# Smaller rows for the cache shift copies, placed earlier, and sample value products dealt out between projection and output steps

## The chip, the core and the metric

The kernel runs on one core of one Trainium2 chip. Its engines are TensorE (PE, with weight loads shown apart as PEld), VectorE (DVE), ScalarE (ACT), GpSimd (POOL) and SyncE (SP); the last three also issue DMAs, each through a queue of its own. The metric is the device time of one execution in microseconds, lower is better. Everything is float32.

## What is computed

A two-layer decoder trunk over 256 prompt tokens and 32 sample tokens (8 sequences of 4). Per layer, from the reference:

```python
xn = rms(x, g_mix)
q, k, v, zb, gb, u, vc = _mixer_front(xn, w_in, ...)          # one input projection
ya = attention over 3 groups (window, dilation), 2 heads each; samples also read the KV caches
yb = gb * _conv3(zz, conv_w)                                  # gated convolution
yc = u * (W_s vc + b)                                         # chunked gating
h  = x + concat([ya, yb, yc]) @ w_out
y  = h + _peer(rms(h, g_ffn), ...)                            # top-16 of 16384 experts, 8 heads
...
return o, lse, kv_all[:, -lb:]                                # sample caches, shifted by 4 rows
```

The shifted caches are outputs: per layer and sequence, rows 4 and up of caches of 128, 512 and 2048 rows are copied to rows 0 and up of the output (the four new rows are written apart). A row is 1 KB.

## The kernel before

Each engine has one hand-written instruction stream; semaphores order them. A layer has a front (projections, attention, convolution, gating, output projection, about 240 us) and an expert stage (product-key routing, then 266 columns of gathered expert rows, about 800 us).

**Weights.** SP loads weight chunks into two slots of `wring` (`load_w`, L382): a chunk goes into a slot when the chunk two before it has been used (semaphores `in_ps` for the 12 input chunks, `h_ps` for the four `w_out` chunks of two output blocks each, then `qf_ps`). `w_loaded` tells TensorE that one has landed.

**Transfers on the other queues.** GpSimd (L447 to L510) loads, in the order of its program, the keys of four sequences ahead (`load_k`), the query rows of two sequences ahead, broadcast to 128 partitions (`load_q`), and the values (`load_v`); a new query load follows each `key_dots` of VectorE (semaphore `kq_done`), with a cache load behind it; the values of sequences 0 to 2 are loaded behind the fourth. ScalarE issues the cache shifts: `shift(l, b)` (L634) makes three copies from DRAM to DRAM for sequence b, each written as 16 rows; eight calls stand between other steps of ScalarE's stream, the first behind the norm of the sample gate rows (L730), the last behind the fourth `h_square` (L765).

**The front on TensorE** (L1363 on). Outputs of the input projection run in the order of `OUTS` over three PSUM banks; each is eight steps (k) of 128 x 128 weights against 288 tokens (`out`, L1214). Between them stand logits, transposed probabilities, values and gating (`mix`). Behind `mix` come `gb0`, the values of the first token tile, `gb1`; then TensorE waits for `kq_summed` (all eight `key_dots` of VectorE, L1118), transposes the old logits (L1421), waits for the sample probabilities (`prob_done`), transposes them (L1426), multiplies the new values (L1432) and runs the sample value products (L1437 to L1441): per sequence one product of 8 columns for the near group and eight of 2 columns, each with 128 x 128 cache values as weights. `pv_done` lets VectorE add the parts (L1136, `yas_done`). Then the output projection: eight blocks j of eight steps, in banks j % 3, with a mean-of-squares product two blocks behind (L1459); VectorE adds the residual (L1141), ScalarE squares (`h_square`).

**The sample softmax.** VectorE runs `key_dots` 0 to 7 between other steps, signals `kq_summed`, then `mixed` (gating times u), reads the old logits from PSUM (L1123), takes the maxima (`softmax_max`), runs the convolution (`conv_taps`, `conv_keep`) and then `softmax_share`, which waits for ScalarE's exponentials (`exps(l, 2, ...)`, L755). `exps` stands in ScalarE's stream behind the copy of `gb1`.

## Time and profile before

| | |
|---|---|
| median of 3 runs | 2112.83 us (2112.02 to 2112.85) |
| the profiled execution | 2118.35 us |
| its span, first to last instruction | 2116.6 us |
| busy share: PE, DVE, ACT, POOL | 81%, 55%, 28%, 32% |
| front of layer 1 in the span | about 1080 to 1320 us |
| DMA, mean over the span | 351 GB/s |

The rows below come from one profiled execution of the program. A timeline row tells start and duration in microseconds, the engine, the line of the kernel, the operation, out<-in, shapes, how many instructions are merged, and in brackets how long the engine had been idle and what ended that. A float32 product appears as two instructions (MATMUL) with two weight loads (LDWEIGHTS). PEclk is the granted clock of TensorE as a share of 2.4 GHz.

### The profile page before, as it was taken

To read this page: it belongs to the slowest core of one execution; us is meant where nothing else is said; L and a number is where in the kernel's file an instruction comes from. 1 tells how busy PE (TensorE), PEld (TensorE's weight loads), DVE (VectorE), ACT (ScalarE), POOL (GpSimd) and SP (SyncE) were. 2 spreads that over 40 slices of the span, in tenths; PEclk is the share of its full clock that TensorE was granted. 3 is DMA by queue.
4 is the path that set the end of the run, shared out by engine and by line. 5 is a ranking of instruction groups with operands and counts; after the bars stand their busy time and mean duration, and the time that the engine had idled before them with its cause. 6 is when DMAs were issued, how large, how long until landed. Compare 5 with 4: busy or idle time off the path is not lost.

```text
span 2116.6 us, 16784 instructions
## 1 busy us (share of the span) xinstructions
PE 1705.4 (81%) x5096; PEld 885.0 (42%) x5096; DVE 1159.9 (55%) x2743; ACT 587.5 (28%) x1820; POOL 685.6 (32%) x686
## 2 busy tenths in 40 slices
PE   7985998977878878777789679998778877787776
PEld 4664876433333323222245466753333333332321
DVE  2453045677776776454526321557776757744444
ACT  1231013223333333222322201133333333322222
POOL 3012002544444544433300020134444443443331
PEclk9996799989889999999999759998998998999999
DMA  5598237999999999999948953679999999999997
GB/s 197 193 385 311 93 118 300 401 420 421 420 420 420 420 420 421 420 421 421 420 153 311 367 167 132 244 279 421 420 420 421 420 421 420 420 421 420 420 421 288
DMA packets 104562, 742.24 MB, mean 351 GB/s; under 512 B 14859, under 2 KB 15958, under 8 KB 23704
## 3 DMA queue, kind: packets, MB, share of 16 engines
q0 software_dynamic: 92480, 640.11, 73.9%
...
q10 hardware_dynamic: 1792, 43.85, 5.5%
...
## 4 chain that ended last, share of the span: by engine, by line
DMA 48%; PE 33%; DVE 11%; ACT 3%; issue 2%; DVEq 1%; another core or an unknown queue 1%; ACTq 1%; POOL 0%; SPq 0%; POOLq 0%
DMA arena<-peer_uv,idx 22%; PE bank L1359 13%; DMA wring<-peer_uv,idx 8%; DMA qf<-peer_uv,idx 6%; DMA yt<-peer_uv,idx 5%; PE bank L1331 5%; PE bank L1229 4%; PE bank L1455 3%; DVE arena L1065 3%; PE bank L1441 3%; PE bank L1224 3%; DMA scores<-qrows 2%; DMA wring<-w_col 2%; DMA wring<-peer_wq 1%
## 5 line engine op out<-in xcount | busy, mean ns | idle before, releaser
L1359 PE MATMUL bank<-arena,diag 128*128 128x512 f32 (+1 forms) x1472 | 725.6, 643 | 206.1 <-ACT diag L676 206.1
L523 POOL DMA_INDIRECT arena<-peer_uv,idx x368 | 393.5, 1069 | 756.7 <-PE bank L1359 511.6
L1065 DVE SCALAR_TENSOR_TENSOR arena<-arena,xn 128x1024 f32<-128x1024 f32 x368 | 445.7, 1225 | 343.3 <-DMA arena<-peer_uv,idx 341.7
L1359 PEld LDWEIGHTS bank<-arena,diag 128*128 128x128 f32 (+1 forms) x1472 | 275.7, 194 | 640.1 <-issue 328.8
L668 ACT ACTIVATE act<-hid 128x2 f32<-128x2 f32 x288 | 58.6, 203 | 936.2 <-DVE arena L1065 593.3
L1359 PE MATMUL bank<-qf,diag 128*128 128x512 f32 (+1 forms) x336 | 169.5, 643 | 48.4 <-ACT diag L676 48.3
L676 ACT ACTIVATE diag<-ident,weight 128x128 f32<-128x128 f32 (+1 forms) x576 | 194.7, 385 | 21.2 <-issue 1.7
L1359 PE MATMUL bank<-wring,diag 128*128 128x512 f32 x320 | 155.8, 626 | 37.6 <-ACT diag L676 37.6
L1229 PE MATMUL bank<-xt,wring 128*128 128x288 f32 x512 | 142.6, 438 | 46.7 <-DVE yt L959 27.7
L1065 DVE SCALAR_TENSOR_TENSOR qf<-qf,xn 128x1024 f32<-128x1024 f32 x84 | 102.2, 1224 | 79.4 <-DMA qf<-peer_uv,idx 79.1
L671 ACT ACTIVATE weight<-act,gate 128x1 f32<-128x1 f32 x576 | 138.4, 287 | 20.2 <-issue 0.4
L1331 PE MATMUL bank<-xt,wring 128*128 128x288 f32 x512 | 132.8, 422 | 11.5 <-DVE xt L1146 7.5
L1065 DVE SCALAR_TENSOR_TENSOR wring<-wring,xn 128x1024 f32<-128x1024 f32 x80 | 97.4, 1225 | 79.7 <-DMA wring<-peer_uv,idx 79.2
L1229 PEld LDWEIGHTS bank<-xt,wring 128*128 128x128 f32 x512 | 103.7, 206 | 80.2 <-issue 30.3
L523 POOL DMA_INDIRECT qf<-peer_uv,idx x84 | 94.7, 1127 | 130.7 <-PE bank L1359 121.7
L523 POOL DMA_INDIRECT wring<-peer_uv,idx x80 | 89.6, 1120 | 146.0 <-PE bank L1359 89.4
L1359 PEld LDWEIGHTS bank<-qf,diag 128*128 128x128 f32 (+1 forms) x336 | 62.0, 191 | 147.7 <-ACT diag L676 74.3
L1331 PEld LDWEIGHTS bank<-xt,wring 128*128 128x128 f32 x512 | 100.7, 198 | 41.0 <-issue 8.3
L1359 PEld LDWEIGHTS bank<-wring,diag 128*128 128x128 f32 x320 | 61.9, 200 | 127.4 <-issue 68.0
L1359 PE MATMUL bank<-yt,diag 128*128 128x512 f32 (+1 forms) x176 | 88.4, 627 | 8.3 <-ACT diag L676 8.3
L1065 DVE SCALAR_TENSOR_TENSOR yt<-yt,xn 128x1024 f32<-128x1024 f32 x44 | 53.9, 1224 | 37.2 <-DMA yt<-peer_uv,idx 37.2
L1224 PE MATMUL bank<-wring,xt 128*128 128x352 f32 (+1 forms) x192 | 64.2, 495 | 10.8 <-DMA wring<-w_tok 5.6
...
## 6 DMA issues: line engine op xcount, KB each, us to landing
...
wring<-w_col SPq DMA_DIRECT2D x16, 1024.0 KB, 6.6
wring<-peer_wq SPq DMA_DIRECT2D x16, 1024.0 KB, 5.6
qf<-cache_rows POOLq DMA_DIRECT2D x24, 576.0 KB, 7.7
...
wring<-w_out SPq DMA_DIRECT2D x8, 1024.0 KB, 11.3
...
scores<-qrows POOLq DMA_DIRECT2D x8, 768.0 KB, 14.5
```

What stands on the lines that cost most here:

```text
L523: pool.indirect_dma_start(out=ring[j], out_offset=None, in_=io["peer_uv"], in_offset=bass.IndirectOffsetOnAxis(ap=idx[:, n:n + 1], axis=0) ...
L668: a.activation(act[:, c0:c1], hid[:, c0:c1], ACT.Gelu_apprx_tanh)
L671: a.activation(weight[:, n:n + 1], act[:, n:n + 1], ACT.Copy, scale=gate[:, n:n + 1])
L676: a.activation(diag[:, n % 16, 0:w], mask, ACT.Copy, scale=weight[:, n:n + 1]).then_inc(diag_done, 1)
L1065: last = v.scalar_tensor_tensor(out=ring[j][:, 0:D], in0=ring[j][:, 0:D], scalar=1.0, in1=xn[:, i, :], op0=ALU.mult, op1=ALU.mult, accum_o ...
L1224: last = pe.matmul(b[0:ROWS[i], 0:TOK_W], xt[:, k, cols_of(i)], w[:, k, :], start=(k == 0), stop=(k == KCH - 1))
L1229: last = pe.matmul(b[:, 0:TOKENS], w[:, k, j * P:(j + 1) * P], xt[:, k, :], start=(k == 0), stop=(k == KCH - 1))
L1331: last = pe.matmul(bank[2 * (chunk % 2) + j][:, 0:TOKENS], w[:, k, j * P:j * P + P], xt[:, k, :], start=(k == 0), stop=(k == KCH - 1))
L1359: last = pe.matmul(bank[b0 + half][0:r, :], diag[:, n % 16, 0:r], ring[SLOT_OF[n]][:, D + 512 * half:D + 512 * half + 512], start=False, s ...
L1441: last = pe.matmul(pv_sum[:, g, :, n], vc[b][:, 4 * (g - 1) + t, :], pts[:, 2 * g:2 * g + 2, n], start=True, stop=True)
L1455: last = pe.matmul(bank[j % 3][:, 0:TOKENS], w[:, k, (j % 2) * P:(j % 2 + 1) * P], yt[:, k, :], start=(k == 0), stop=(k == KCH - 1))
```

## The change

The shift copies are written as 16, 64 and 256 rows (about 8 KB each) and their eight calls stand earlier in ScalarE's stream, from the copy of A1 on. On TensorE the old logits are transposed ahead of `gb0`, behind the wait for `kq_summed`. `gb1` is cut into single steps: two ahead of the new values, the other six each with one step of `sample_values` (one token: two products, with the 8-column product of its sequence at the first token). Steps k = 6, 7, 5, 3, 4 of the first four output blocks follow, each with one more sample value; steps 0 to 2 of these blocks stand behind `yas_done`, the other four blocks whole behind them. Output blocks use four banks (`h_bank`). On VectorE the old logits come ahead of `mixed` and the convolution behind `softmax_share`; on ScalarE the copy of `gb1` stands behind the softmax and the values of the samples, so that `exps` follows the copy of `gb0`, shift 5 and `ya_copy`.

```diff
@@ -41,6 +41,8 @@
 
 OUTS = ("A0", "A1", "B0", "B1", "q0", "q1", "q2", "k0", "k1", "k2", "AS", "BS", "xb0", "gc0", "xb1", "gc1",
         "T1", "T2", "u1", "u2", "mx0", "mx1", "gb0", "gb1")
+PV_ORDER = (0, 1, 2, 4, 5, 6, 7, 3)
+OPEN_OUT = 4
 BY_DVE = ("gc0", "gc1", "T2", "mx0", "mx1")
 BY_ACT = tuple(n for n in OUTS if n not in BY_DVE or n == "T2")
 CHUNKS = (("A", ("A0", "A1")), ("B", ("B0", "B1")), (0, ("q0", "q1")), (1, ("q2", "k0")), (2, ("k1", "k2")),
@@ -299,6 +301,7 @@
         pnew_sum = bank[7][:, 0:NG * NS].rearrange("p (g n) -> p g n", g=NG)
         pv_sum = bank[3][:, 0:NG * NS * 2].rearrange("p (g h n) -> p g h n", g=NG, h=2)
         ms_of = (3, 4, 5, 3, 4, 5)
+        h_bank = (0, 1, 2, 4, 0, 1, 2, 4)
         score_bank = (6, 7, 6, 7, 0, 1, 2, 3, 6)
         skew = nc.dram_tensor("skew", (HEADS, P, PITCH), F32, kind="Internal").ap()
         qrows = nc.dram_tensor("qrows", (NS, AW), F32, kind="Internal").ap()
@@ -633,11 +636,11 @@
 
             def shift(l, b):
 
-                for (win, _), src, dst in zip(GROUPS, ("cache_a_kv_w128", "cache_a_kv_w512", "cache_a_kv_w2048"),
-                                              ("kvs128", "kvs512", "kvs2048")):
+                for (win, _), src, dst, rows in zip(GROUPS, ("cache_a_kv_w128", "cache_a_kv_w512", "cache_a_kv_w2048"),
+                                                    ("kvs128", "kvs512", "kvs2048"), (16, 64, 256)):
                     s_ = io[src].rearrange("l b r k h d -> l b (r k h d)")[l, b, NT * 256:win * 256]
                     d_ = io[dst].rearrange("l b r k h d -> l b (r k h d)")[l, b, 0:(win - NT) * 256]
-                    a.dma_start(d_.rearrange("(q n) -> q n", q=16), s_.rearrange("(q n) -> q n", q=16)).then_inc(shift_out, 16)
+                    a.dma_start(d_.rearrange("(q n) -> q n", q=rows), s_.rearrange("(q n) -> q n", q=rows)).then_inc(shift_out, 16)
 
             def h_square(l, j):
 
@@ -705,10 +708,12 @@
                     xs_copy(l, 2)
                     tok_out(l, "A1")
                     norm_root(l, 2)
+                shift(l, 0)
                 tok_out(l, "B0")
                 tok_out(l, "B1")
                 cv_squares(l, (0, 1))
                 cv_sqrt(l, 1, (0, 1))
+                shift(l, 1)
                 qk_out(l, 0)
                 qk_out(l, 1)
                 qk_out(l, 2)
@@ -727,14 +732,13 @@
                 tok_out(l, "BS")
                 cv_squares(l, (2,))
                 cv_sqrt(l, 2, (2,))
-                shift(l, 0)
                 col_out(l, "xb0", xbt[:, 0, :])
                 a.wait_ge(row_ps, 2 * l + 2)
                 a.activation(kvn[:, 0, :], bank[6][0:NS, 0:AW], ACT.Copy).then_inc(row_copied, 1)
-                shift(l, 1)
+                shift(l, 2)
                 exps(l, 0, 2 * P, P, lgp[:, 1])
                 col_out(l, "xb1", xbt[:, 1, :])
-                shift(l, 2)
+                shift(l, 3)
                 a.wait_ge(in_ps, len(OUTS) * l + OUTS.index("T1") + 1)
                 a.activation(xbt[0:64, 2, :], out_bank("T1")[0:64, 0:TOKENS], ACT.Copy)
                 a.activation(gu[64:128, 0, :], out_bank("T1")[64:128, 0:TOKENS], ACT.Gelu_apprx_tanh).then_inc(took_a, 1)
@@ -742,26 +746,25 @@
                 prob_copy(l, 0, 1)
                 a.wait_ge(in_ps, len(OUTS) * l + OUTS.index("T2") + 1)
                 a.activation(gt[0:64, 2, :], out_bank("T2")[64:128, 0:TOKENS], ACT.Copy).then_inc(took_a, 1)
-                shift(l, 3)
                 col_out(l, "u1", gu[:, 1, :], ACT.Gelu_apprx_tanh)
+                shift(l, 4)
                 ya_copy(l, 0, 1)
                 col_out(l, "u2", gu[:, 2, :], ACT.Gelu_apprx_tanh)
                 prob_copy(l, 1, 0)
-                shift(l, 4)
                 col_out(l, "gb0", gt[:, 0, :])
+                shift(l, 5)
                 ya_copy(l, 1, 0)
-                col_out(l, "gb1", gt[:, 1, :])
-                shift(l, 5)
                 exps(l, 2, P + NS, NS, lgs)
-                shift(l, 6)
                 a.wait_ge(probt_ps, 3 * l + 3)
                 a.activation(pts[:, :, :], pts_ps, ACT.Copy)
                 a.activation(pte[0:NS, :, :], pte_ps[0:NS], ACT.Copy).then_inc(probt_done, 1)
                 a.wait_ge(pnew_ps, l + 1)
                 a.activation(pnew[:, :, :], pnew_sum, ACT.Copy).then_inc(pnew_done, 1)
+                col_out(l, "gb1", gt[:, 1, :])
+                shift(l, 6)
                 for j in range(KCH):
                     h_square(l, j)
-                    if j == 3:
+                    if j == 0:
                         shift(l, 7)
                 a.wait_ge(hms_ps, l + 1)
                 a.activation(rs[:, :], bank[3][:, 0:TOKENS], ACT.Sqrt, bias=eps[:, 0:1]).then_inc(hroot_done, 1)
@@ -1114,18 +1117,18 @@
                 key_dots(l, 6)
                 key_dots(l, 7)
                 v.drain().then_inc(kq_summed, 1)
-                v.wait_ge(in_ps, len(OUTS) * l + OUTS.index("mx1") + 1)
-                v.wait_ge(took_a, by_act(l, "u2"))
-                for i in range(TILES):
-                    mixed(l, i)
                 v.wait_ge(logit_ps, 4 * l + 4)
                 for j in range(2):
                     v.scalar_tensor_tensor(out=lgs[0:NS, 3 * j:3 * j + 3, 0:P], in0=old_ps[j],
                                            scalar=SCALE, in1=sbias[:, 3 * j:3 * j + 3, 0:P], op0=ALU.mult, op1=ALU.add)
                 softmax_max(l, 2, P + NS, NS, lgs)
+                v.wait_ge(in_ps, len(OUTS) * l + OUTS.index("mx1") + 1)
+                v.wait_ge(took_a, by_act(l, "u2"))
+                for i in range(TILES):
+                    mixed(l, i)
+                softmax_share(l, 2, P + NS, NS, lgs)
                 conv_taps(l)
                 conv_keep(l)
-                softmax_share(l, 2, P + NS, NS, lgs)
                 v.wait_ge(took_a, by_act(l, "gb1"))
                 v.tensor_tensor(yt[:, 3:5, :], acc[:, 0:2, :], gt[:, 0:2, :], ALU.mult)
                 v.tensor_tensor(yt[0:64, 5, :], acc[0:64, 2, :], gt[0:64, 2, :], ALU.mult).then_inc(yb_done, 1)
@@ -1138,7 +1141,7 @@
 
                 for j in range(KCH):
                     v.wait_ge(h_ps, 8 * l + j + 1)
-                    v.tensor_tensor(xr[:, j, :], bank[j % 3][:, 0:TOKENS], xr[:, j, :], ALU.add).then_inc(h_done, 1)
+                    v.tensor_tensor(xr[:, j, :], bank[h_bank[j]][:, 0:TOKENS], xr[:, j, :], ALU.add).then_inc(h_done, 1)
                 v.wait_ge(hroot_done, l + 1)
                 v.reciprocal(rs[:, :], rs[:, :])
                 v.drain()
@@ -1211,23 +1214,25 @@
                     if old in BY_DVE:
                         pe.wait_ge(took_d, by_dve(l, old))
 
-            def out(l, name):
+            def out(l, name, ks=range(KCH)):
 
                 c = CHUNK_OF[name]
-                pe.wait_ge(w_loaded[c % 2], 16 * (N_W // 2 * l + c // 2 + 1))
-                bank_free(l, name)
+                if 0 in ks:
+                    pe.wait_ge(w_loaded[c % 2], 16 * (N_W // 2 * l + c // 2 + 1))
+                    bank_free(l, name)
                 b = out_bank(name)
                 if name[0] in "AB":
                     i = 2 if name[1] == "S" else int(name[1])
                     w = wring[:, c % 2, 0:KCH * TOK_W].rearrange("p (k n) -> p k n", k=KCH)
-                    for k in range(KCH):
+                    for k in ks:
                         last = pe.matmul(b[0:ROWS[i], 0:TOK_W], xt[:, k, cols_of(i)], w[:, k, :], start=(k == 0), stop=(k == KCH - 1))
                 else:
                     j = CHUNKS[c][1].index(name)
                     w = wring[:, c % 2, 0:KCH * PAIR].rearrange("p (k n) -> p k n", k=KCH)
-                    for k in range(KCH):
+                    for k in ks:
                         last = pe.matmul(b[:, 0:TOKENS], w[:, k, j * P:(j + 1) * P], xt[:, k, :], start=(k == 0), stop=(k == KCH - 1))
-                last.then_inc(in_ps, 1)
+                if KCH - 1 in ks:
+                    last.then_inc(in_ps, 1)
 
             def qk_mean(l, j):
 
@@ -1303,6 +1308,26 @@
                         last = pe.matmul(o[rows, :], tok[0:r, i, AW + h * HD:AW + h * HD + HD], wt, start=False, stop=True)
                 if i != 1:
                     last.then_inc(in_ps, 1)
+
+            def sample_values(l, m):
+
+                b, t = PV_ORDER[m // NT], m % NT
+                if t == 0:
+                    pe.wait_ge(v_in[b], 16 * (l + 1))
+                    r = slice(b * NT, b * NT + NT)
+                    pe.matmul(pv_sum[:, 0, :, r], vc[b][:, 8, :], pts[:, 0:2, r], start=True, stop=True)
+                n = b * NT + t
+                for g in (1, 2):
+                    last = pe.matmul(pv_sum[:, g, :, n], vc[b][:, 4 * (g - 1) + t, :], pts[:, 2 * g:2 * g + 2, n], start=True, stop=True)
+                if m == NB * NT - 1:
+                    last.then_inc(pv_done, 1)
+
+            def out_rows(l, j, k, first, last):
+
+                c = N_IN + j // 2
+                w = wring[:, c % 2, 0:KCH * PAIR].rearrange("p (k n) -> p k n", k=KCH)
+                pe.wait_ge(w_loaded[c % 2], 16 * (N_W // 2 * l + c // 2 + 1))
+                return pe.matmul(bank[h_bank[j]][:, 0:TOKENS], w[:, k, (j % 2) * P:(j % 2 + 1) * P], yt[:, k, :], start=first, stop=last)
 
             def score(l, p):
                 o = bank[score_bank[p]]
@@ -1412,47 +1437,50 @@
                 mix(l, 0)
                 mix(l, 1)
                 mix(l, 2)
-                out(l, "gb0")
-                values(l, 1, 0)
-                out(l, "gb1")
-
                 pe.wait_ge(kq_summed, l + 1)
+                pe.wait_ge(probt_done, 3 * l + 2)
                 for h in range(HEADS):
                     last = pe.transpose(old_ps[h // 3][:, h % 3, :], lgt[:, h, :], ident)
                 last.then_inc(logit_ps, 1)
+                out(l, "gb0")
+                values(l, 1, 0)
                 pe.wait_ge(prob_done, 3 * l + 3)
                 pe.wait_ge(ya_done, 2 * l + 1)
                 for h in range(HEADS):
                     pe.transpose(pts_ps[:, h, :], lgs[0:NS, h, 0:P], ident[0:NS, 0:NS])
                     last = pe.transpose(pte_ps[0:NS, h, :], lgs[0:NS, h, P:P + NS], ident[0:NS, 0:NS])
                 last.then_inc(probt_ps, 1)
+                out(l, "gb1", (0, 1))
                 pe.wait_ge(probt_done, 3 * l + 3)
                 for h in range(HEADS):
                     r = slice(64 * (h % 2), 64 * (h % 2) + 64)
                     last = pe.matmul(pnew_sum[r, h // 2, :], kvn[:, 1, h * HD:h * HD + HD], pte[0:NS, h, :], start=True, stop=True)
                 last.then_inc(pnew_ps, 1)
-                for b in range(NB):
-                    pe.wait_ge(v_in[b], 16 * (l + 1))
-                    r = slice(b * NT, b * NT + NT)
-                    last = pe.matmul(pv_sum[:, 0, :, r], vc[b][:, 8, :], pts[:, 0:2, r], start=True, stop=True)
-                    for t in range(NT):
-                        for g in (1, 2):
-                            n = b * NT + t
-                            last = pe.matmul(pv_sum[:, g, :, n], vc[b][:, 4 * (g - 1) + t, :], pts[:, 2 * g:2 * g + 2, n], start=True, stop=True)
-                last.then_inc(pv_done, 1)
-
+                for m in range(6):
+                    out(l, "gb1", (2 + m,))
+                    sample_values(l, m)
                 pe.wait_ge(ya_done, 2 * l + 2)
-                pe.wait_ge(yb_done, l + 1)
                 pe.wait_ge(took_d, by_dve(l, "mx1"))
+                m = 6
+                for j in range(OPEN_OUT):
+                    for k in (6, 7, 5, 3, 4):
+                        if k == 5 and j == 0:
+                            pe.wait_ge(yb_done, l + 1)
+                        out_rows(l, j, k, k == 6, False)
+                        if m < NB * NT:
+                            sample_values(l, m)
+                            m += 1
+                for m in range(m, NB * NT):
+                    sample_values(l, m)
                 pe.wait_ge(yas_done, l + 1)
                 for j in range(KCH):
-                    c = N_IN + j // 2
-                    w = wring[:, c % 2, 0:KCH * PAIR].rearrange("p (k n) -> p k n", k=KCH)
-                    pe.wait_ge(w_loaded[c % 2], 16 * (N_W // 2 * l + c // 2 + 1))
-                    if j >= 3:
-                        pe.wait_ge(h_done, 8 * l + j - 2)
-                    for k in range(KCH):
-                        last = pe.matmul(bank[j % 3][:, 0:TOKENS], w[:, k, (j % 2) * P:(j % 2 + 1) * P], yt[:, k, :], start=(k == 0), stop=(k == KCH - 1))
+                    if j < OPEN_OUT:
+                        for k in range(3):
+                            last = out_rows(l, j, k, False, k == 2)
+                    else:
+                        pe.wait_ge(h_done, 8 * l + j - 3)
+                        for k in range(KCH):
+                            last = out_rows(l, j, k, k == 0, k == KCH - 1)
                     last.then_inc(h_ps, 1)
                     if j >= 2:
                         pe.wait_ge(hsq_done, 8 * l + j - 1)
```

## Rows read from the trace of the kernel before

**Rows 1.** Windows: stretch, length, busy time of each engine (instructions), clock, DMA, GB/s
```profile
1130.00:1200.00 70.00, 57.88 (x285) 39.20 (x284) 39.79 (x58) 21.65 (x52) 7.83 (x15) 0.89 0.98 378
1240.70:1271.50 30.80, 30.80 (x146) 30.79 (x144) 0.00 (x0) 0.25 (x1) 0.00 (x0) 0.50 0.18 52
1276.60:1290.00 13.40, 13.40 (x57) 10.51 (x56) 1.37 (x3) 1.33 (x3) 0.00 (x0) 1.00 0.22 79
1443.90:1450.60 6.70, 5.69 (x7) 2.52 (x8) 4.46 (x8) 2.61 (x10) 0.93 (x1) 0.50 1.01 419
850.00:1000.00 150.00, 112.39 (x257) 43.83 (x256) 72.76 (x118) 41.01 (x150) 56.81 (x58) 1.00 1.01 420
```

**Rows 2.** DMA: shift queue (packets, MB, share); issues with KB each, median landing
```profile
q10 hardware_dynamic: 1792, 43.85, 5.5%
...
qf<-cache_rows POOLq DMA_DIRECT2D x24, 576.0 KB, 7.7
...
wring<-w_out SPq DMA_DIRECT2D x8, 1024.0 KB, 11.3
...
scores<-qrows POOLq DMA_DIRECT2D x8, 768.0 KB, 14.5
```

**Rows 3.** Timeline of layer 1's front, from the small logits to `gb1`
```profile
1160.69 1.26 PE L1266 MATMUL bank<-arena 64*128 64x128 f32 x12
...
1170.57 5.93 PE L1229 MATMUL bank<-xt,wring 128*128 128x288 f32 x16 [8.62 <-DMA wring<-w_col]
...
1184.77 1.21 DVE L874 TENSOR_TENSOR cand<-scores,qf 128x1024 f32<-128x1024 f32 x1
...
1186.87 0.53 POOL L457 DMA_DIRECT2D scores<-qrows  x1 [15.07 <-DVE cand L876]
...
1212.04 1.23 DVE L874 TENSOR_TENSOR cand<-scores,qf 128x1024 f32<-128x1024 f32 x1 [19.80 <-DMA scores<-qrows]
...
1220.64 6.48 PE L1229 MATMUL bank<-xt,wring 128*128 128x288 f32 x16 [13.77 <-DVE yt L959]
```

**Rows 4.** VectorE's signal that all key dots are summed, both layers
```profile
L1118 DVEq EVENT_SEMAPHORE  x2: 21/21/21, 183.0 to 1219.7; - x2
```

**Rows 5.** Timeline of layer 0, `key_dots(6)`
```profile
175.35 1.22 DVE L874 TENSOR_TENSOR cand<-scores,qf 128x1024 f32<-128x1024 f32 x1 [20.36 <-DMA scores<-qrows]
```

**Rows 6.** Timeline of layer 1, the first query load and its first use
```profile
1125.70 0.55 POOL L457 DMA_DIRECT2D scores<-qrows  x1 [1.59 <-DMA qrows<-diag]
...
1130.50 1.23 DVE L874 TENSOR_TENSOR cand<-scores,qf 128x1024 f32<-128x1024 f32 x1 [0.40 <-DMA scores<-qrows]
```

**Rows 7.** Timeline of layer 1, sample softmax to the first sample value product
```profile
1227.16 2.01 ACTq L640 DMA_DIRECT2D kvs<-cache_a_kv_w  x3
1229.20 1.28 ACT L612 ACT_TABLE_LOAD   x1 [1.64 <-issue]
...
1233.02 0.19 ACT L614 ACTIVATION_READ_ACCUMULATOR arena<-arena,nmax 32x1 f32 x1
...
1236.03 0.15 DVE L908 TENSOR_TENSOR part<-esum,share 32x6 f32<-32x6 f32 x1
...
1236.92 1.15 DVE L918 TENSOR_TENSOR arena<-arena,part 32x960 f32<-32x960 f32 x1
...
1240.69 0.59 PE L1437 MATMUL bank<-arena 128*128 128x8 f32 x2
```

**Rows 8.** Chain that ended last, layer 1: start, duration, what (instructions)
```profile
1241.29 3.40 PE bank L1441 x16
...
1272.46 13.93 PE bank L1455 x48
...
1304.34 3.89 PE bank L1455 x16
```

**Rows 9.** Instructions of the output projection, ns min/median/max, first and last start
```profile
L1455 PE MATMUL bank<-yt,wring x256: 406/406/818, 235.3 to 1307.8; 128*128 128x288 f32 x128
```

**Rows 10.** Landing of the third `w_out` pair, layer 1, issued at 1282.5
```profile
DMA to landing us min/median/max: 4.8/4.8/4.8
```

## The prediction

> **What bounds the kernel now.** I read the windows first (clock and DMA rate of the stages), then the timeline of the second layer's front (1080 to 1310 us), then the DMA issues. The two expert stages are long stretches at a steady DMA rate, 420 GB/s [rows 1]; the change leaves them alone, so whatever a front saves or loses passes to the span, once per layer. All times below are from the one profiled execution: span 2116.6 us, that execution 2118.35 us, median of the runs 2112.83 us. I carry differences over to the median.
>
> Two things in the front matter. First, transfers. One `shift` call moves 43.85 MB / 16 = 2.74 MB, in packets of 24 KB on average [rows 2], while a weight row has 8 KB. While shifts run, the weights of T1 come late: TensorE, free at 1160.69 + 1.26 = 1161.95, waits 8.6 us until 1170.57. The query rows of `key_dots(6)`, issued at 1186.87, are first used at 1212.04, after VectorE has idled 19.8 us [rows 3]; layer 0 shows the same wait, 20.4 us [rows 5]. An earlier pair of the same loads, with no shift running, was issued at 1125.70 and used at 1130.50, 4.8 us later [rows 6]. The end of the key dots, which I call T, is 1219.7 [rows 4]; from it hang the old logits, the sample softmax, the sample values and the output projection.
>
> Second, TensorE's clock. The sample value products run from 1240.70 to 1271.5 at a granted clock of 0.50 throughout, that is at 1.2 GHz, and weight loads fill that stretch; the output projection behind it runs at 1.00, that is 2.4 GHz [rows 1].
>
> **The change, step by step (layer 1).**
>
> *Smaller rows, earlier shifts.* Shifts 0 and 1 move to about 1092 and 1104, where nothing waits for a transfer. The T1 weights, issued at 1151.33, then share with one shift only: 1.05 MB at half of 378 to 420 GB/s [rows 1] is 5.0 to 5.6 us, and some 2 us of latency still end before 1161.95. I take the whole 8.6 us; T1 also runs at full clock, 3.9 us for 16 instructions [rows 8] instead of 5.9 [rows 3]. So all that follows comes 10.6 us earlier, and the load of query rows 6 is issued at 1176.3 instead of 1186.87.
>
> When do query rows 6 and 7 land? I count what the queues carry from 1160 on: two shifts 5.48 MB, four query loads 3.15 MB, six cache loads 3.54 MB, three weight loads 3.15 MB, together 15.3 MB (sizes [rows 2]). The rate lies between the 378 GB/s of this stretch and the 420 of the expert stage [rows 1]; at the middle, 0.40 MB per us, it takes 38.3 us, to 1198.3. One `key_dots` follows, 3.85 us (two take 1219.7 - 1212.04 = 7.7 us) [rows 3, 4]: **T moves from 1219.7 to 1202.1, a gain of 17.6 us**. Ends: landing after 4.8 us as in [rows 6] gives 1176.3 + 4.8 + 7.7 = 1188.8, a gain of 30.9; after the 25.2 us of [rows 3], 1209.2, a gain of 10.5. I take the byte count, since the queues stay full in this stretch (0.98 [rows 1]).
>
> In sentences apart: the Trainium skill, "DMA: Bandwidth & Descriptors", section "Queues, rings and completion order", says that each DMA engine goes round its queues packet by packet, and that a packet usually holds several descriptors. The late landing in [rows 3] agrees with the first. By the second, rows of 8 KB could be gathered into packets as large as before, the gain would be the low end, and the time that of the slower rival below.
>
> *More rows per copy.* ScalarE's queue issues the three copies of a shift in 2.01 us [rows 7]. I take no more for 336 rows than for 48, and 1 us per shift as the upper end. Behind shift 1 only the copies of q0 wait, about 1 us, covered by q1 and q2 on TensorE.
>
> *From T to the first sample value.* Before, 1240.69 - 1219.7 = 21.0 us [rows 4, 7]. After, TensorE runs the old-logit transposes and then `gb0`, which stood ahead of the wait. The block behind such a wait, at 1220.64, takes 6.5 us because the clock starts low [rows 3], so gb0 ends near T + 7.4. ScalarE then has in this order the gb0 copy 0.4, shift 5 2.0, the `ya` copy 0.5, the table load 1.3 and the exponentials 2.7 (1230.5 to 1233.2); VectorE's `softmax_share` follows with 2.0 (1236.03 to 1238.07) [rows 7]. `exps` now stands behind gb0's copy and shift 5 in ScalarE's queue, and that eats what moving the convolution taps behind the softmax gives. Probabilities stand at T + 16.7; the transposes, their copy, the first two steps of gb1 (hidden by that copy) and the new values end at **T + 20.8 against T + 21.0**. `mixed` and the convolution run on VectorE meanwhile; yb is ready near T + 35 and first used near T + 36, a thin cover: what it is late by, TensorE waits.
>
> *The dealt-out stretch.* It holds 26 big products (six of gb1, 20 of the output) with 26 sample values between them, then six values alone. TensorE has stood for some 8 us while ScalarE and VectorE work, so it enters at 0.50, as before, where the same wait was followed by 0.50 for all 30.8 us [rows 1]. Does the mixture lift it? A stretch of the expert stage that began at 0.50 stayed there for 6.7 us though TensorE was busy 5.69 of them, while another held 1.00 for 150 us with 112.39 busy [rows 1]: the level there is the level that stays. I take 0.50. A big product lasts 2 x 0.243 us at full clock (3.89 for 16 instructions [rows 8]) and twice that, 0.97, at half ([rows 9]: 406 and 818 ns). A sample value is four weight loads of 0.2125 us (3.40 for 16 [rows 8]); one hides under the big product ahead of it, but the next big product's own load then lies open, so 0.85 remain. A step is 1.82 us, 26 are 47.3; seven near-group products at 0.45 (30.8 / 8 - 3.40) 3.2; the last six values 5.5. Sum 56.0: T + 76.8. VectorE's addition, 0.9 (1271.5 to 1272.46 [rows 1, 8]): T + 77.7.
>
> *The rest of the output.* Twelve products and two mean products at 0.485 are 6.8, plus the 2.3 us by which the first three blocks exceed 3 x 3.89 while the clock rises [rows 8]: T + 86.8. **A new wait:** the third pair of w_out columns is loaded once two blocks are done (T + 82.7) and needed when four are, 4 us later; before, two whole blocks lay between. Such a load alone lands in 4.8 us [rows 10]; with shift 7 issued beside it I take 7, a stall of 2.9, to T + 89.7. Four blocks with their means, 4 x 4.37 = 17.5: **T + 107.2**. Before, the last block ended at 1304.34 + 3.89 = 1308.2 = T + 88.5 [rows 8]. The stretch loses 18.7 us: 12.6 for 26 big products at half clock, some 3 for gb1's six steps, which ran within a wait before, 2.9 for the weights. Ends: three or five open loads per step instead of four, 5.5 us less or more; no stall 2.9 less; a landing of 11.3 us [rows 2] 4.3 more.
>
> **Sum per layer:** -17.6 + 18.7 = +1.1; layer 0 shows the same waits, so +2 us: 2112.8 + 2 = **2115 us**. Two large terms cancel.
>
> **The rivals.**
> *Full clock in the dealt-out stretch.* A step is then 0.485 + 4 x 0.107 = 0.91, the stretch ends near T + 49 and, with the same weight stall, the output at T + 77.3: 11.2 us gained per layer instead of 18.7 lost, 2112.8 - 2 x (17.6 + 11.2) = 2055. For it: 1.00, once there, stays at partial load [rows 1]. Against it: the 8 us wait right ahead. The Trainium skill, "TensorE: Matmul & The Clock Gate", section "Why this matters for your kernels", advises against gaps between bursts, because an idle TensorE falls back to half rate; the 0.50 behind the wait in [rows 1] agrees, and by it the time is that of the forecast.
> *Query rows served sooner.* GpSimd's queue gets through ahead of shift 4: T near 1195, a gain of 24.7, and 2115 - 14 = 2101. For it: 4.8 us in [rows 6].
> *Slower: the query rows still land late.* A key load and three value loads stand ahead of query rows 6 in GpSimd's one queue, and shift 4 runs beside them. If these rows land more than 18 us after issue (1202.1 - 7.7 - 1176.3), T is later than I say; at 25.2 us the gain is 10.5 and the time 2115 + 14 = 2129. It is also the case in which smaller rows don't do what they say.
>
> **How the numbers follow.** Forecast 0.40, with its own range of 2105 to 2125 (some 3 us of error per term and layer); rows sooner 0.28; rows late 0.24; full clock 0.08. About 0.2%, 4 us, is what a measurement of this kernel can tell from no change. Of the forecast I put 0.12 faster, 0.17 the same, 0.11 slower; rows sooner and rows late are on their sides but for 0.02 each. Faster 0.46, same 0.21, slower 0.33. The range, 2090 to 2132, leaves out the full clock, the far part of rows sooner and little above.
>
> **What would show each step.** T1's products follow the logits without a wait for w_col; query rows 6 land 12 to 18 us after issue; the key dots end some 17 us earlier against the front's start; the granted clock in the dealt-out stretch is 0.50 and big products there last 0.8 us instead of 0.4; TensorE waits for w_out ahead of the fifth block. I am wrong if that stretch shows 1.00, or if T gains less than 10 or more than 25 us.

## The result, and the profile after

The changed kernel takes 2139.70 us (median of 4 runs, 2137.48 to 2142.50) against 2112.43 us for the kernel before beside it: ratio 1.0126, 95% interval 1.0114 to 1.0138. It is 27 us **slower**; the forecast was 2115, with a range that ended at 2132. The profiled execution of the changed kernel lasted 2137.79 us (span 2136.1). That of before lay 6 us above its median, so the two profiles differ by less than the medians do.

I use three marks in each layer's front: its start (the first product of `A0`), T (the end of the last key dot; the prediction takes the signal behind it, 0.2 us later) and the end of the last output block. In layer 1 of the changed kernel the front starts at 1090.34, T is 1218.75 and the output ends at 1330.60.

First the windows of layer 1 (stretch, length, busy time of PE, PEld, DVE, ACT and POOL with instructions, granted clock, DMA share, GB/s), to be laid beside [rows 1]:

```profile
1160.00:1219.00 59.00, 41.78 (x223) 30.90 (x222) 33.18 (x47) 16.08 (x42) 6.79 (x13) 0.83 0.93 353
1170.80:1214.50 43.70, 30.87 (x172) 22.65 (x170) 22.65 (x32) 12.51 (x32) 6.26 (x12) 0.82 0.95 365
1219.00:1240.00 21.00, 13.31 (x69) 9.69 (x68) 11.35 (x39) 5.65 (x19) 9.42 (x17) 0.66 0.67 226
1240.00:1288.00 48.00, 48.00 (x165) 40.83 (x164) 1.12 (x2) 0.41 (x1) 1.11 (x2) 0.50 0.22 80
1288.00:1294.00 6.00, 5.87 (x28) 5.78 (x28) 0.02 (x1) 0.00 (x0) 0.00 (x0) 0.50 0.00 0
1294.00:1331.00 37.00, 27.64 (x101) 21.06 (x102) 4.05 (x10) 3.10 (x7) 0.00 (x0) 0.86 0.43 160
```

The second line is a part of the first, from 1160 in the old front's time to the landing of query rows 7. The dealt-out stretch (fourth and fifth line) stands at 0.50 from end to end, though TensorE is busy in 48.00 of 48 us, and the DMA engines are busy 0.22 and 0.00 of it. The last line has idle time on TensorE: 27.64 busy of 37.

Then the shift queue on the page (packets, MB, share of 16 engines' span), against the first line of [rows 2]:

```profile
q10 hardware_dynamic: 1792, 43.85, 5.6%
```

The diff asks for seven times as many rows (336 per shift instead of 48). The queue shows **the same 1792 packets as before**. In the packed traces of both kernels 768 of these have 4 bytes; the data moves in 1024, of 7,936, 32,512 and 65,408 bytes. So the data packets averaged 43 KB before the change already, not the 24 KB of the prediction, which divided by all 1792.

The timeline ahead of T (start, duration, engine, line, what; in brackets the idle time before it and what ended it), to be read beside [rows 3, 4]:

```profile
1172.07 1.26 PE L1271 MATMUL bank<-arena 64*128 64x128 f32 x12
1173.56 2.69 PE L1233 MATMUL bank<-xt,wring 128*128 128x288 f32 x10 [0.22 <-DMA wring<-w_col]
...
1186.85 6.65 PE L1233 MATMUL bank<-xt,wring 128*128 128x288 f32 x16 [3.95 <-DMA wring<-w_col]
...
1188.84 0.53 POOL L460 DMA_DIRECT2D scores<-qrows  x1 [5.64 <-DVE cand L879]
...
1196.18 0.53 POOL L460 DMA_DIRECT2D xn<-qrows  x1 [6.30 <-DVE cand L879]
...
1211.27 1.23 DVE L877 TENSOR_TENSOR cand<-scores,qf 128x1024 f32<-128x1024 f32 x1 [13.54 <-DMA scores<-qrows]
...
1217.00 1.75 DVE L881 TENSOR_REDUCE arena<-cand 128x24 f32<-128x1536 f32 x1
```

T1's wait for `w_col` is 0.22 us (1.11 in layer 0), where it was 8.6; a later chunk is now waited for 3.95 us (3.22), where it was 0.58 (1.14). Query rows 6 are used 22.4 us after their issue, where 12 to 18 were forecast. Query rows 7, issued at 1196.18, land 18.3 us later, at 1214.5, just before VectorE takes them at 1215.08.

The dealt-out stretch and what follows it:

```profile
1233.93 0.31 PE L1450 MATMUL bank<-ident,arena 32*128 32x32 f32 x1 [7.69 <-DVE arena L921]
...
1240.29 1.31 PE L1233 MATMUL bank<-xt,wring 128*128 128x288 f32 x2
1241.39 0.85 PE L1321 MATMUL bank<-arena 128*128 128x2 f32 x4
1242.10 1.31 PE L1233 MATMUL bank<-xt,wring 128*128 128x288 f32 x2
...
1298.34 1.80 ACTq L643 DMA_DIRECT2D kvs<-cache_a_kv_w  x3
...
1299.33 3.72 SPq L397 DMA_DIRECT2D wring<-w_out  x2
...
1311.99 5.52 PE L1330 MATMUL bank<-yt,wring 128*128 128x288 f32 x16 [8.81 <-DMA wring<-w_out]
...
1326.56 4.04 PE L1330 MATMUL bank<-yt,wring 128*128 128x288 f32 x16
```

Ahead of the stretch TensorE stands still for 7.69 us, until the sample probabilities are there. A step (one big product, one sample value) takes 1242.10 - 1240.29 = 1.81 us. Shift 7 is issued 1 us ahead of the third `w_out` pair; TensorE waits 8.81 us for that pair, and the block behind the wait takes 5.52 us instead of 4.04, because the clock has fallen meanwhile (0.74 over 1312 to 1317.4, 1.00 over 1317.8 to 1331).

### The profile page after: what moved, and what is told of

It is laid out like the page before. It is cut to its first block, busy times and chain, and to the rows that moved or that the text cites. A ratio compares the mean times of both kernels' runs of the same rounds, so it can differ in the third digit from the quotient of the medians.

```text
span 2136.1 us, 16786 instructions
## 1 busy us (share of the span) xinstructions
PE 1721.7 (81%) x5096; PEld 895.3 (42%) x5096; DVE 1160.8 (54%) x2743; ACT 587.7 (28%) x1820; POOL 682.0 (32%) x686
## 3 DMA queue, kind: packets, MB, share of 16 engines
q10 hardware_dynamic: 1792, 43.85, 5.6%
## 4 chain that ended last, share of the span: by engine, by line
DMA 48%; PE 34%; DVE 10%; ACT 3%; issue 2%; DVEq 1%; POOL 1%; ACTq 1%; SPq 0%; POOLq 0%
DMA arena<-peer_uv,idx 22%; PE bank L1384 11%; DMA wring<-peer_uv,idx 8%; DMA qf<-peer_uv,idx 6%; PE bank L1356 6%; DMA yt<-peer_uv,idx 5%; PE bank L1330 4%; PE bank L1233 4%; DMA scores<-qrows 3%; DVE arena L1068 3%; PE bank L1228 2%; PE bank L1321 2%; DMA wring<-w_col 2%; DMA wring<-w_out 1%; DVE wring L1068 1%
## 5 line engine op out<-in xcount | busy, mean ns | idle before, releaser
L1384 PE MATMUL bank<-arena,diag 128*128 128x512 f32 (+1 forms) x1472 | 718.8, 638 | 210.0 <-ACT diag L679 209.9
L526 POOL DMA_INDIRECT qf<-peer_uv,idx x84 | 90.4, 1076 | 133.3 <-PE bank L1384 123.8
L526 POOL DMA_INDIRECT wring<-peer_uv,idx x80 | 85.4, 1067 | 139.7 <-PE bank L1384 91.6
L1330 PE MATMUL bank<-yt,wring 128*128 128x288 f32 x256 | 105.4, 554 | 19.0 <-DMA wring<-w_out 17.6
```

The source lines that it names most:

```text
L526: pool.indirect_dma_start(out=ring[j], out_offset=None, in_=io["peer_uv"], in_offset=bass.IndirectOffsetOnAxis(ap=idx[:, n:n + 1], axis=0) ...
L1330: return pe.matmul(bank[h_bank[j]][:, 0:TOKENS], w[:, k, (j % 2) * P:(j % 2 + 1) * P], yt[:, k, :], start=first, stop=last)
L1384: last = pe.matmul(bank[b0 + half][0:r, :], diag[:, n % 16, 0:r], ring[SLOT_OF[n]][:, D + 512 * half:D + 512 * half + 512], start=False, s ...
```

## The experiments

The table has all runs. "To T" is from the front's start to T, "to the end" from T to the end of the output, both for layers 0 / 1, read from the timelines. The last column is the median time; the kernel before lay between 2111.4 and 2113.9 beside them.

| kernel | to T | to the end | sum | us |
|---|---|---|---|---|
| before | 139.6 / 140.0 | 87.9 / 88.7 | 227.5 / 228.7 | 2112.4 |
| changed | 128.0 / 128.5 | 113.7 / 111.8 | 241.7 / 240.3 | 2139.7 |
| e1_place | 126.3 / 127.2 | 92.2 / 94.4 | 218.5 / 221.6 | 2096.9 |
| e2_deal | 139.7 / 139.5 | 104.2 / 102.7 | 243.9 / 242.3 | 2144.8 |
| e3_rows | 152.3 / 148.3 | 111.3 / 115.0 | 263.6 / 263.3 | 2179.8 |
| e4_shift7 | 128.4 / 128.7 | 104.1 / 102.4 | 232.6 / 231.1 | 2120.2 |
| e5_warm | 127.0 / 126.9 | 75.0 / 77.0 | 202.0 / 203.9 | 2064.5 |
| e6_early7 | 129.0 / 128.4 | 89.6 / 87.6 | 218.6 / 216.0 | 2089.4 |
| e7_late4 | 116.8 / 118.9 | 89.1 / 91.0 | 206.0 / 209.9 | 2070.1 |
| e8_late6 | 116.6 / 117.2 | 95.3 / 95.0 | 211.9 / 212.1 | 2077.8 |
| e9_both | 118.7 / 119.1 | 96.5 / 95.0 | 215.2 / 214.0 | 2089.2 |
| e10_rows2 | 235.2 / 232.9 | 209.6 / 210.6 | 444.8 / 443.5 | 2546.9 |
| e11_mend | 119.1 / 118.6 | 74.8 / 76.4 | 193.9 / 195.0 | 2046.1 |
| e12_exp | 118.8 / 117.9 | 91.5 / 88.5 | 210.3 / 206.4 | 2075.5 |
| e13_rows16 | 138.6 / 139.8 | 114.6 / 115.7 | 253.2 / 255.5 | 2162.1 |
| e14_best | 128.8 / 131.5 | 92.9 / 91.9 | 221.7 / 223.3 | 2105.5 |

The two sums explain the times: for the changed kernel they grow by 14.2 + 11.6 = 25.8 us and the median by 27.3; for each other run the two agree within 6 us. Little outside the fronts matters here.

**Which part loses: the places of the copies, or the dealing out?** e1 has the calls of `shift` where the change puts them and nothing else; e2 is the changed kernel with those calls back. For instance, in e1:

```diff
+                shift(l, 0)
                 tok_out(l, "B0")
...
-                    if j == 3:
+                    if j == 0:
                         shift(l, 7)
```

> The kernel before with one part of the change alone: the eight shift calls stand where the change puts them among ScalarE's steps; the order on TensorE and VectorE, and the rows, stay as before. Theory (the earlier copies pay, the dealt-out products lose): the key dots end 11 to 12 us earlier per layer against the front's start, the output behind them moves along, and the time is 2112 - 2 x 11.5 = 2089, 2085 to 2100. Rival (the earlier copies only move the collision, so that the loss of the changed kernel has its root in them): no gain at the end of the output, 2108 or more.

> The changed kernel with the eight shift calls back at the places they had before: the dealing out alone. Theory (from the end of the key dots to the end of the output it costs 23.4 us a layer, of which the late w_out pair is about 7 and goes here, since shift 7 is issued later than that load): 2112 + 2 x 16.4 = 2145, 2138 to 2155. Rival (the dealing out costs little, and the moved copies make the loss): under 2125.

e1: 2096.9 us, ratio 0.9928 (0.9905 to 0.9951). T comes 13 us earlier, but 4 to 6 us of that are lost behind it. e2: 2144.8, ratio 1.0150 (1.0133 to 1.0167): nothing gained ahead of T, 14 to 16 us lost behind it. So the places pay and the dealing out loses. The two do not add up to the changed kernel: 2112.4 - 17.0 + 30.9 = 2126, 13 us less than measured. The next two runs find these.

**Shift 7 beside the third w_out pair.** e4 is the changed kernel, e6 is e1, both with:

```diff
                 shift(l, 6)
+                shift(l, 7)
...
-                    if j == 0:
-                        shift(l, 7)
```

> The changed kernel with shift 7 right behind shift 6, in a stretch in which the queues stood empty, instead of beside the load of the third w_out pair. Theory (that load's 12.5 us are the copy's doing): it lands in some 5 us, TensorE waits 1 to 2 us instead of 8.8, the block behind it keeps its full clock (2 us), and the time is 2139.7 - 2 x 9 = 2121, 2116 to 2127. Rival (the load is late for another reason, its own issue or the fourth pair): landing over 9 us, time within 5 us of 2139.7.

> The kernel before with the earlier shift copies alone, and with shift 7 right behind shift 6. No dealing out. Theory (the third w_out pair, which landed after 11.4 and 12.8 us with shift 7 beside it, lands in 5): from the end of the key dots to the end of the output 88 us again instead of 92.2 and 94.4, time 2097 - 10 = 2087, 2082 to 2092. Rival (the 4 to 6 us belong to something else in that stretch): 2092 or more.

e4: 2120.2 us, e6: 2089.4 (ratio 0.9880, 0.9864 to 0.9896), both as the theory had it. The issue of the third pair, with the fourth 3 us behind it, in the DMA view of the changed kernel and of e4 (KB each, median us to landing):

```profile
wring<-w_out SPq DMA_DIRECT2D x2, 1024.0 KB, 12.4
```

```profile
wring<-w_out SPq DMA_DIRECT2D x2, 1024.0 KB, 4.8
```

TensorE's wait for it, in the waits view of e4 (total, times, longest us), against 8.8 in the changed kernel:

```profile
PE bank L1329 <- DMA wring<-w_out: 1.1, 1, 1.1
```

So 19.5 us of the changed kernel's time (2139.7 - 2120.2) are one copy in the wrong place. In e1 the same copy cost 7.5 (2096.9 - 2089.4), since two whole blocks lie there between the load's issue and its use. The difference, 12 us, is nearly all of the 13 that e1 and e2 lacked to add up.

**The clock in the dealt-out stretch.** e5 is e4 with idle products in two waits of TensorE:

```diff
                 values(l, 1, 0)
+                w = wring[:, CHUNK_OF["gb1"] % 2, 0:KCH * PAIR].rearrange("p (k n) -> p k n", k=KCH)
+                for k in range(15):
+                    pe.matmul(bank[4][:, 0:TOKENS], w[:, 0, P:2 * P], xt[:, 0, :], start=True, stop=True)
                 pe.wait_ge(prob_done, 3 * l + 3)
...
                 out(l, "gb1", (0, 1))
+                for k in range(2):
+                    pe.matmul(bank[4][:, 0:TOKENS], w[:, 0, P:2 * P], xt[:, 0, :], start=True, stop=True)
                 pe.wait_ge(probt_done, 3 * l + 3)
```

> The changed kernel with shift 7 right behind shift 6 and with idle work added: 15 products into bank 4, whose results nobody reads, while TensorE waits for the sample probabilities, and 2 more while it waits for their transposes to be copied. Nothing else differs. It puts the level ahead of the dealt-out stretch at 1.00. Theory (the level that is there when the mixture starts is the level that stays): the granted clock is 1.00 through the stretch, a step lasts 0.9 us instead of 1.82, the stretch 28 instead of 54.7, and the time is 2120 - 2 x 25 = 2070, 2060 to 2080. Rival (the mixture itself cannot hold the level): the clock falls to 0.50 early in the stretch and the time is 2112 to 2122.

e5: **2064.5 us**, ratio 0.9780 (0.9759 to 0.9800), with work added. Windows and timeline of layer 1:

```profile
1179.00:1199.00 20.00, 19.77 (x101) 14.51 (x102) 9.97 (x31) 5.64 (x19) 9.22 (x16) 0.86 0.73 240
1199.00:1226.00 27.00, 27.00 (x183) 24.38 (x183) 2.50 (x11) 0.41 (x1) 1.31 (x2) 0.99 0.71 244
```

```profile
1199.34 0.73 PE L1232 MATMUL bank<-xt,wring 128*128 128x288 f32 x2
1199.91 0.50 PE L1320 MATMUL bank<-arena 128*128 128x2 f32 x4
1200.27 0.73 PE L1232 MATMUL bank<-xt,wring 128*128 128x288 f32 x2
```

The wait for the sample probabilities in the waits view of e5 (total, times, longest us), against 7.69 in the changed kernel:

```profile
PE bank L1452 <- DVE arena L920: 0.2, 1, 0.2
```

The same mixture runs at 2.4 GHz, a step in 0.93 us instead of 1.81, and the level holds for 27 us; in e4 it stands at 0.50 over 1233 to 1288. So it is the wait ahead of the stretch, not the mixture, that cost 56 us in two layers (2120.2 - 2064.5). The Trainium skill, "TensorE: Matmul & The Clock Gate", section "Why this matters for your kernels", advises against idle gaps between bursts; the pair e4 and e5 agrees, with 0.50 and 0.99 behind the same wait, once idle and once filled.

**What makes the query rows late.** e7 is e6 with shifts 4 and 5 taken from their places and put with 6 and 7 behind ScalarE's copy of the new sample values; e8 moves shifts 2 and 3 there too.

```diff
                 a.activation(pnew[:, :, :], pnew_sum, ACT.Copy).then_inc(pnew_done, 1)
+                shift(l, 4)
+                shift(l, 5)
                 shift(l, 6)
                 shift(l, 7)
```

> As the last, and shifts 4 to 7 all behind ScalarE's copy of the new sample values, some 23 us after the key dots: none of them runs beside query rows 6 and 7 any more. Theory (the copies beside them make these rows late): rows 6 land in 12 to 16 us instead of 20.6, the key dots end 5 to 7 us earlier, 2087 - 12 = 2075, 2068 to 2082. Rival (the queue order on GpSimd and the cache loads make them late): landing over 19 us, 2084 or more.

> As the last, and shifts 2 and 3 there too, so that six copies, 16.4 MB or 39 us at 420 GB/s, lie between some 23 and 62 us after the key dots, and only two ahead of them. Theory (bytes ahead of the key dots set their end): 5.5 MB less there, 13 us at 420 GB/s, of which some 9 to 13 come off a layer as far as TensorE's own work ahead lets them, 2075 - 22 = 2053, 2045 to 2066. Rival (TensorE or VectorE bounds that stretch by then): within 8 us of the last. Slower than the last if the copies reach the third w_out pair.

e7: 2070.1 us, ratio 0.9798 (0.9781 to 0.9814). The landing of query rows 6, layer 1, in the DMA views of e6 and then e7:

```profile
scores<-qrows POOLq DMA_DIRECT2D x1, 768.0 KB, 21.8
```

```profile
scores<-qrows POOLq DMA_DIRECT2D x1, 768.0 KB, 11.2
```

The landing is 10.6 us shorter and T comes 9.5 to 12.2 us earlier, with the same order in GpSimd's queue. e8: 2077.8 us; "2045 to 2066" was wrong. T does not move further (116.6 / 117.2), and the third pair lands late again (14.9 and 14.0 us after its issue), as the last sentence of the expectation feared. The timeline of VectorE in e8 says why T stays:

```profile
1155.88 0.17 DVE L926 TENSOR_TENSOR arena<-bank,arena 64x32 f32<-64x32 f32 x1
1155.97 1.21 DVE L873 TENSOR_TENSOR cand<-scores,qf 128x1024 f32<-128x1024 f32 x1
...
1169.21 1.22 DVE L873 TENSOR_TENSOR cand<-scores,qf 128x1024 f32<-128x1024 f32 x1 [5.76 <-DMA scores<-qrows]
```

`key_dots(4)` follows VectorE's softmax without a wait, so its rows are there early and VectorE's own order decides when the buffer for rows 6 comes free. No copy runs beside rows 6 there, and they still take 7.9 and 11.0 us (layers 0 and 1) against the 4.8 of [rows 6]: the other loads cost something too.

**Both gains together.** e9 is e5 with the same move of shifts 4 and 5; 6 and 7 stay behind the copy of gb1.

> The kernel with the dealing out and the idle products that hold TensorE's clock, and with shifts 4 and 5 behind ScalarE's copy of the new sample values (6 and 7 follow as they stood): nothing runs beside query rows 6 and 7 but loads. Theory (the two gains are in different stretches, one ahead of the end of the key dots and one behind it, and add up): key dots 10 us a layer earlier, rows 6 landing in 11 to 13 us, the output 75 to 77 us behind the key dots, 2064.5 - 20 = 2045, 2038 to 2052. Rival (11 MB of copies within the dealt-out stretch, now 28 us long, reach the third w_out pair or the transposed products): 2055 or more, with that load landing after more than 8 us.

e9: 2089.2 us, slower than e5. The theory fell and the rival was right, though with another load: the *second* w_out pair landed 19.1 and 18.6 us after issue. TensorE's timeline in layer 1:

```profile
1217.54 0.73 PE L1329 MATMUL bank<-yt,wring 128*128 128x288 f32 x2
1218.11 0.50 PE L1320 MATMUL bank<-arena,qf 128*128 128x2 f32 x4
1227.17 1.33 PE L1329 MATMUL bank<-yt,wring 128*128 128x288 f32 x2 [8.56 <-DMA wring<-w_out]
...
1229.43 1.31 PE L1329 MATMUL bank<-yt,wring 128*128 128x288 f32 x2
```

The wait is 8.56 us, and all steps behind it take twice as long (granted clock 1.00 over 1200 to 1218.5, 0.50 over 1227.2 to 1252): the level lost in the wait does not come back in the mixture. e11 puts the two at the end of the key dots, and e12, shown against e11, also moves the exponentials:

```diff
+                a.wait_ge(kq_summed, l + 1)
+                shift(l, 4)
+                shift(l, 5)
                 col_out(l, "gb0", gt[:, 0, :])
```

```diff
                 shift(l, 5)
+                exps(l, 2, P + NS, NS, lgs)
                 col_out(l, "gb0", gt[:, 0, :])
                 ya_copy(l, 1, 0)
-                exps(l, 2, P + NS, NS, lgs)
```

The idle products ahead of the probabilities are 11 in e11 and 4 in e12.

> The dealing out with the idle products (11 here), and shifts 4 and 5 issued as soon as the key dots have ended, so that they are through before the second w_out pair is loaded; shifts 6 and 7 behind the copy of gb1. Theory (in the last run but one the second pair, 19 us late beside shifts 4 and 5, broke the dealt-out stretch and with it the clock; ahead of that load the copies harm nothing): the pair lands in 5 to 8 us, the clock is 1.00 through the stretch, the output ends 74 to 77 us behind the key dots, and these come 9 us earlier than without the move, 2064.5 - 18 = 2046, 2036 to 2054. Rival (the copies now delay the value rows or that pair all the same): output later than 82 us behind the key dots, 2060 or more.

> As the last, with the sample exponentials ahead of gb0's copy on ScalarE and 4 idle products. Theory (the change put the exponentials behind gb0's copy, for which TensorE needs some 6 us after the key dots; their maximum is ready 4.2 us after the key dots): first sample value some 3 to 4 us earlier, time 6 to 8 us below the last. Rival (TensorE's gb0 and the key dots' own value products bound that stretch, or the clock is lost with fewer idle products): within 3 us of the last, or above it.

e11: **2046.1 us**, ratio 0.9687 (0.9669 to 0.9705), the best of this study: 67 us below the kernel before and 94 below the changed one. Its dealt-out stretch in layer 1:

```profile
1182.00:1211.00 29.00, 28.96 (x199) 26.15 (x196) 3.33 (x13) 0.67 (x2) 1.31 (x2) 0.99 0.71 247
```

e12: 2075.5 us. The first sample value did come 3.0 and 4.6 us earlier, but the second pair was then issued earlier too (20 us behind T instead of 23 to 24), some 3 us before the large copy of shift 5 had landed (in e11 that copy landed about when the pair was issued or 1 us ahead), and it landed after 18.4 and 15.6 us instead of 6.9 and 4.9. TensorE waited for it, and the clock was gone (1.00 over 1201 to 1206, 0.50 over 1212 to 1240; so four idle products held it up to the wait):

```profile
PE bank L1330 <- DMA wring<-w_out: 6.5, 2, 5.5
```

That shift 5's tail is what the pair met is read from these times; no run tells it from the six copies issued beside the pair, which e11 has as well.

**Rows that really have 8 KB.** In e3 neighbours in the list of rows lie 128 KB apart; in e10 the outer dimension is 2 (even and odd rows); in e13 even and odd rows are two copies, so that neighbours lie 16 KB apart and each copy has many rows to spread. e14 is e11 with the copies of e13.

```diff
-                    a.dma_start(d_.rearrange("(q n) -> q n", q=rows), s_.rearrange("(q n) -> q n", q=rows)).then_inc(shift_out, 16)
+                    a.dma_start(d_.rearrange("(a q n) -> q a n", q=16, a=rows // 16), s_.rearrange("(a q n) -> q a n", q=16, a=rows // 16)).then_inc(shift_out, 16)
```

For the two larger windows, e10 and then e13:

```diff
...
+                        d_, s_ = (x.rearrange("(q b n) -> b q n", b=2, q=rows // 2) for x in (d_, s_))
+                    a.dma_start(d_, s_).then_inc(shift_out, 16)
```

```diff
+                    for odd in range(2):
+                        d2, s2 = (x.rearrange("(q b n) -> b q n", b=2, q=rows // 2)[odd] for x in (d_, s_))
+                        a.dma_start(d2, s2).then_inc(shift_out, 16)
```

> The changed kernel; the rows of a copy are taken in an order in which neighbours in the list are not neighbours in memory, so that they stay 8 KB. Same bytes. Theory (the copies still move in 64 KB packets in the changed kernel, and a loader beside them waits for each): q10 shows some 6100 packets instead of 1792, query rows 6 land 12 to 18 us after issue instead of 22, the third w_out pair 7 us instead of 12.5, and the time is 2139.7 - 2 x (6 + 5) = 2118, 2110 to 2128. Rival 1 (bytes decide, not packets): packets many, landings and time as in the changed kernel, 2136 to 2143. Rival 2 (many small packets cost rate or issue time): over 2145, ScalarE's issue of a shift clearly above 2.0 us.

> The changed kernel, with the 8 KB rows of the two larger copies taken as all even rows and then all odd rows: as many small packets as in the run with 16 rows between neighbours, but neighbours in the list are only 16 KB apart in memory. Theory (the packet of 8 KB itself is served at a lower rate than one of 64 KB): q10 some 6100 packets, its time again 7 to 8% of 16 engines' span, time 2170 to 2190. Rival (it was the long stride that made those packets slow): the time of q10 back near 5.6%, landings shorter than in the changed kernel, 2136 or less.

> The changed kernel, with the two larger copies of each shift issued as two copies each, one of the even and one of the odd rows of 8 KB: the rows can't be merged, neighbours are 16 KB apart, and each copy has 32 or 128 rows to spread over the engines. Two more issues per shift, some 1.2 us of ScalarE's queue. Theory (small packets let the loads through, and the long stride was what spoilt the first run with such rows): q10 about 6100 packets at 5 to 6% of 16 engines' span, query rows 6 land 12 to 18 us after issue instead of 22, the third w_out pair in under 10 us, time 2115 to 2130. Rival 1 (many small packets on all engines are slow whatever their stride): q10 over 7%, 2160 or more. Rival 2 (bytes alone count): landings and time as in the changed kernel, 2134 to 2146.

> The fastest kernel so far (dealing out, idle products, shifts 4 and 5 at the end of the key dots), with the copies issued as in the last run. Theory (small packets let the loads through): shifts 2 and 3 are all that runs ahead of the key dots there, so 2 to 4 us a layer, 2038 to 2043. Rival 1 (slow packets): the copies last longer and reach the second w_out pair, the clock falls in the dealt-out stretch, 2065 or more. Rival 2 (bytes alone): 2044 to 2050.

e3: 2179.8 us, ratio 1.0308 (1.0288 to 1.0328); e13: 2162.1, ratio 1.0229 (1.0206 to 1.0252); e14: 2105.5, ratio 0.9971 (0.9960 to 0.9983), 59 us above e11. The shift queue of e3, e10 and e13 in this order, against 1792 packets and 5.6%:

```profile
q10 hardware_dynamic: 6144, 43.85, 7.7%
```

```profile
q10 hardware_dynamic: 5696, 43.84, 4.2%
```

```profile
q10 hardware_dynamic: 6656, 43.85, 6.9%
```

Now the packets are there, and in e3 and e13 the same bytes take more of the engines' time: 43.85 MB over 0.056 x 16 x 2136.1 us is 22.9 GB/s per engine in the changed kernel, 16.3 in e3, 18.4 in e13. The loads beside them suffer: query rows 6 of e13 in layer 1,

```profile
1209.51 0.53 POOL L460 DMA_DIRECT2D scores<-qrows  x1 [10.89 <-DVE cand L884]
...
1234.57 1.23 DVE L882 TENSOR_TENSOR cand<-scores,qf 128x1024 f32<-128x1024 f32 x1 [17.29 <-DMA scores<-qrows]
```

are used 25.1 us after issue, later than with 64 KB packets (22.4; in e3 they land after 36.4 and 27.1), and T is 10 to 11 us later than in the changed kernel. e14 misses as e13 does: T comes 10 to 13 us later than in e11, and its second w_out pair lands after 15.7 and 14.5 us. Rival 1 of e13 and of e14 holds in its times: copies in small packets do not let these loads through.

What makes them slow stays open, for the size alone does not. In the packed traces of e3 and e13 only the packets of the largest copies are slow (8,176 bytes in 541 and 473 ns on average, 15.1 and 17.3 GB/s); those of the middle copies, 8,128 bytes, take 346 and 344 ns, 23.5 GB/s, as the large packets do. In e10 the two kinds take 315 and 314 ns.

e10 at 2546.9 us is another matter, and as a test of the stride it is inconclusive. ScalarE's queue stood in the issue of one copy, and the copies crept on a tenth of the engines (issue in the timeline; first columns of the DMA view of 180 to 240 us):

```profile
189.64 46.67 ACTq L647 DMA_DIRECT2D kvs<-cache_a_kv_w  x1
```

```profile
DMA  1111111111111189999995111111111111111141
GB/s 49 55 55 55 49 55 49 55 55 49 55 49 65 54 279 328 377 414 419 417 407 222 51 53 54 57 51 51 54 51 60 49 55 55 55 49 55 55 129 49
```

The Trainium skill, "DMA: Bandwidth & Descriptors", section "Why a DMA increments its semaphore by 16 and not by 1", lets the slowest dimension that isn't 1 set how many engines a transfer is spread over; a dimension of 2 agrees with a busy share of one tenth and some 54 GB/s in this view.

## Why the prediction was wrong, step by step

In short: the step that failed is the landing of two loads that run beside copies, the query rows ahead of T (T gained 11.6 us instead of 17.6) and the third w_out pair behind it (a stall of 8.8 us instead of 2.9). Both were priced too low, and the mechanisms around them were right.

- **Smaller rows: a premise that failed, but not what made the kernel slower.** The prediction took rows of 8 KB as what the chip moves. Neighbouring rows stayed in the large packets (1792 before and after). The sentence set apart, that rows could be gathered into packets as large as before, named the outcome; the forecast gave it only to a rival. Gathering is not what the runs show, though: rows that are not neighbours went one to a packet (e3: 16 x 336 rows and the 768 of 4 bytes are its 6144). And the kernels whose rows really are small are slower still (e3 and e13 than the changed kernel, e14 than e11).
- **T 17.6 us earlier: mis-sized, 11.6.** What came earlier came through the places of the calls alone (e1 has 13 us with no change to the rows). T1's wait went as forecast (0.22 left of 8.6), the 3.95 us for a later chunk were not foreseen. The byte count was right in kind: it set 15.3 MB and 38.3 us up to the landing of the last rows, and it took 43.7 us, in which 43.7 us x 365 GB/s = 15.9 MB were moved. The rate was the wrong term: 0.40 MB per us was taken, and 0.365 lies below both ends I had from [rows 1]. The 5.4 us between 38.3 and 43.7 are most of the 6.0 by which the gain of T fell short. Seen from the loads, rows 6 were issued 1.7 us later than forecast (1188.84 less the 10.8 us by which this front starts later, against 1176.3) and landed after 22.3 us instead of at most 18. This is the rival "query rows still land late", whose gain of 10.5 is close to the measured 11.6, and e7 shows its cause: the copies beside the loads (21.8 against 11.2 us; e9 and e11, with the dealing out, have 9.2 to 11.2 too). The rival's other reason, the loads ahead in GpSimd's queue, weighs less: they stand there in e7 too, and the rows land after 11.2 us.
- **T to the first sample value: right in sum, in part by luck.** Forecast 20.8, measured 20.0 and 20.4. The probabilities came at T + 14.8 and 15.2 instead of 16.7 (the terms as printed add up to 16.3), and from there to the first value it took 5.2 us instead of 4.1.
- **The clock and the step: right.** 0.50 throughout, a step of 1.81 against 1.82, the end of the stretch at T + 74.7 and 75.1 against 76.8. Without the late pair (e2, e4) the stretch from T to the end grows by 13.7 to 16.3 us; the forecast without its stall was 18.7 - 2.9 = 15.8.
- **The new wait for w_out: right in kind, mis-sized.** I let the pair land after 7 us, with 2.9 of stall. It landed after 12.5, the stall was 8.8, and the fallen clock cost 1.5 more in the next block (5.52 against 4.04). The upper end that I had, 11.3 of [rows 2], was the nearer row: it is the median of loads which partly ran beside copies, as this one did; [rows 10] ran beside none.
- **More rows per copy: right for the wrong reason.** Three issues take 1.80 us (2.01 in [rows 7]); they move the same 1792 packets. Where the rows really are small, in e3, they take 1.84 to 1.89.
- **The sum.** Forecast -17.6 + 18.7 = +1.1 per layer, measured -11.6 + 24.5 = +12.9. About half of the miss of 2 x 11.8 us is T, the other half the wait for w_out. Both are loads that landed later beside copies than the sum allowed. They were treated as independent and went wrong together, which is why the range was too narrow above. Neither of the two signs of being wrong came: the stretch stayed at 0.50 and T gained 11.6, so the signs did not cover two smaller misses at once. Either alone would have left the time near 2127 (2112.8 + 2 x 6.9 or 2 x 7.1), inside the range.
- **The rival of the full clock** had its step (0.91, measured 0.93) right, and the condition too: TensorE must not stand still ahead of the stretch. Its end, T + 77.3, is near the 75.0 and 77.0 of e5, but it holds 2.9 us for a late pair, which e5 does not have (wait 1.0); without them it is 74.4.
